# Placing the routing weights of two token groups back to back in front of two up tiles

### What is the reference?

```python
def peer(h, w_q, sub_keys, u, v):
    ...
        q = (xb @ w_q).reshape(tb, PEER_HEADS, 2, PEER_KEY_DIM)
        sc = jnp.einsum('thpk,hpnk->thpn', q, sub_keys).astype(jnp.float32)
        s1, i1 = lax.top_k(sc[:, :, 0], PEER_TOPK)
        s2, i2 = lax.top_k(sc[:, :, 1], PEER_TOPK)
        cand = (s1[..., :, None] + s2[..., None, :]).reshape(tb, PEER_HEADS, PEER_TOPK * PEER_TOPK)
        cidx = (i1[..., :, None] * PEER_NKEYS + i2[..., None, :]).reshape(tb, PEER_HEADS, PEER_TOPK * PEER_TOPK)
        top_s, pos = lax.top_k(cand, PEER_TOPK)
        idx = jnp.take_along_axis(cidx, pos, axis=-1)
        gw = jax.nn.softmax(top_s, axis=-1).astype(xb.dtype)
        act = jax.nn.gelu(jnp.einsum('td,thkd->thk', xb, u[idx]), approximate=False)
        return jnp.einsum('thk,thkd->td', act * gw, v[idx])
...
def reference(x, ...):
    for i in range(DEPTH):
        ...
        x = x + token_mixer(h, ...)
        x = x + peer(rmsnorm(x, norm_ffn[i]), peer_wq[i], peer_keys[i], peer_u[i], peer_v[i])
    return rmsnorm(x, norm_final)
```

### Which lines change?

Two groups are placed in a row ahead of each pair of tiles: place, place, tile, tile in place of place, tile, place, tile. The one-hots have 16 slots, 8 of them in `SQ`, and VectorE weighs two groups in a row and then writes the one-hots of two. The banks of the weights stay two, and ScalarE's program is not touched.

```diff
-        O2 = OH[:, :, 0:OW]
-        O1 = OH[:, :, OW:OW + 2 * P]
+        OHX = SQ[:, :, :].rearrange("p t n -> p (t n)").bitcast(F16)[:, 0:8 * (OW + 2 * P)].rearrange(
+            "p (s n) -> p s n", s=8)
+        O2 = [OH[:, k, 0:OW] for k in range(8)] + [OHX[:, k, 0:OW] for k in range(8)]
+        O1 = [OH[:, k, OW:OW + 2 * P] for k in range(8)] + [OHX[:, k, OW:OW + 2 * P] for k in range(8)]
...
-                            o = bank[6 + g][:, i * P:(i + 1) * P]
+                            o = bank[6 + g % 2][:, i * P:(i + 1) * P]
...
                     with pe.Fori(1, HK // SLOTS) as r:
-                        for s in range(SLOTS):
-                            if s % 2 == 0:
-                                pe.wait_ge(L.gelu_done, r * 2 + (HK // 2 + s // 2 - 1))
-                            pe.wait_ge(L.o_ready, r * SLOTS + (s + 1))
-                            pe.wait_ge(L.w_used, r * SLOTS + (s - 1))
-                            place(s % 2)
-                            experts_in(s, r * SLOTS + (HK + s + 1))
+                        for s in range(0, SLOTS, 2):
+                            pe.wait_ge(L.gelu_done, r * 2 + (HK // 2 + s // 2 - 1))
+                            for e in range(2):
+                                pe.wait_ge(L.o_ready, r * SLOTS + (s + e + 1))
+                                pe.wait_ge(L.w_used, r * SLOTS + (s + e - 1))
+                                place(s + e)
+                            for e in range(2):
+                                experts_in(s + e, r * SLOTS + (HK + s + e + 1))
...
-                            t, slot = 4 * g + i, g % 2 * 4 + i
+                            t, slot = 4 * g + i, g % 4 * 4 + i
...
                     one_hot(0)
+                    one_hot(1)
                     for k in range(SLOTS * TURN_ROUND + 4, SLOTS * TURN_ROUND + 8):
                         fold(k)
-                    one_hot(1)
+                    one_hot(2)
+                    one_hot(3)
...
-                    for g in range(GROUPS):
-                        weigh(g)
-                        if g + 2 < GROUPS:
-                            one_hot(g + 2)
-                        if g % 2 == 1 and g >= 5:
-                            weigh_pair((g - 5) // 2)
+                    for q in range(GROUPS // 2):
+                        weigh(2 * q)
+                        weigh(2 * q + 1)
+                        for g in (2 * q + 4, 2 * q + 5):
+                            if g < GROUPS:
+                                one_hot(g)
+                        if q >= 2:
+                            weigh_pair(q - 2)
```

More of the change, by code:

```diff
@@ L945, in place @@
                         for i in range(4):
-                            o = bank[6 + g][:, i * P:(i + 1) * P]
+                            o = bank[6 + g % 2][:, i * P:(i + 1) * P]
                             for a in range(2):
-                                mm = nc.tensor.matmul(o, O2[:, 4 * g + i, 0:P], O1[:, 4 * g + i, a * P:(a + 1) * P],
+                                mm = nc.tensor.matmul(o, O2[4 * g + i][:, 0:P], O1[4 * g + i][:, a * P:(a + 1) * P],
                                                       start=(a == 0), stop=(a == 1))
@@ L985, in _ @@
                     rounds_wide(TURN_ROUND, HK // SLOTS)
-                    for s in range(SLOTS):
-                        if s % 2 == 0:
[L989 to L992, removed]
-                        place(s % 2)
-                        experts_in(s, HK + s + 1)
-                    with pe.Fori(1, HK // SLOTS) as r:
-                        for s in range(SLOTS):
-                            if s % 2 == 0:
-                                pe.wait_ge(L.gelu_done, r * 2 + (HK // 2 + s // 2 - 1))
-                            pe.wait_ge(L.o_ready, r * SLOTS + (s + 1))
-                            pe.wait_ge(L.w_used, r * SLOTS + (s - 1))
-                            place(s % 2)
-                            experts_in(s, r * SLOTS + (HK + s + 1))
+                    for s in range(0, SLOTS, 2):
+                        pe.wait_ge(L.folded, N_WIDE - 1 + s // 2)
+                        for e in range(2):
+                            pe.wait_ge(L.o_ready, s + e + 1)
+                            if s:
+                                pe.wait_ge(L.w_used, s + e - 1)
+                            place(s + e)
+                        for e in range(2):
+                            experts_in(s + e, HK + s + e + 1)
+                    with pe.Fori(1, HK // SLOTS) as r:
+                        for s in range(0, SLOTS, 2):
+                            pe.wait_ge(L.gelu_done, r * 2 + (HK // 2 + s // 2 - 1))
+                            for e in range(2):
+                                pe.wait_ge(L.o_ready, r * SLOTS + (s + e + 1))
+                                pe.wait_ge(L.w_used, r * SLOTS + (s + e - 1))
+                                place(s + e)
+                            for e in range(2):
+                                experts_in(s + e, r * SLOTS + (HK + s + e + 1))
                     def experts_out(s, ready, first=False, last=False):
@@ L1875, in one_hot @@
                         for i in range(4):
-                            t, slot = 4 * g + i, g % 2 * 4 + i
-                            V.tensor_scalar(O2[:, slot, 0:3 * IC].rearrange("p (a b) -> p a b", a=3), iota3[:, :, 0:IC],
+                            t, slot = 4 * g + i, g % 4 * 4 + i
+                            V.tensor_scalar(O2[slot][:, 0:3 * IC].rearrange("p (a b) -> p a b", a=3), iota3[:, :, 0:IC],
                                             slotT[:, 1, t:t + 1], None, ALU.is_equal)
                             parts = PS[:, 2 + t // P, 0:2 * P].rearrange("p (a n) -> p a n", a=2)[:, :, t % P]
-                            ins = V.scalar_tensor_tensor(out=O1[:, slot, :].rearrange("p (a n) -> p a n", a=2),
+                            ins = V.scalar_tensor_tensor(out=O1[slot].rearrange("p (a n) -> p a n", a=2),
                                                          in0=bc(iota1, 1, 2), scalar=slotT[:, 0, t:t + 1],
```

### What did one profiled run look like?

The page is one execution under the profiler, slowest core; times in us unless marked ns, Lnnn a source line. Parts: engine busy times, 40 slices in busy tenths (PEclk is TensorE's granted clock), DMA queues, the critical chain, the costliest instruction groups (busy, mean ns, idle before and its releaser), DMA issues.

```text
span 1961.0 us, 39380 instructions
## 1 busy us (share of the span) xinstructions
PE 1935.7 (99%) x13126; PEld 1750.7 (89%) x13126; DVE 1186.3 (60%) x2802; ACT 961.2 (49%) x1521; POOL 1242.2 (63%) x624
## 2 busy tenths in 40 slices
PE   9999999999999999999999999999999999999998
PEld 9888899899999888888898889998999998888886
DVE  4654499368898444444456536983688974444444
ACT  5644445444444444444555544454444444444444
POOL 6446688877776555555474476888777765555553
PEclk9999999999999999999999999999999999999999
DMA  6524555554444666655545245555444445555553
GB/s 217 179 91 145 187 182 176 190 172 156 155 155 156 196 193 192 195 192 194 187 142 185 87 152 186 183 181 189 165 157 152 158 163 192 195 193 193 192 192 135
DMA packets 93245, 338.48 MB, mean 173 GB/s; under 512 B 10353, under 2 KB 10737, under 8 KB 93169
## 3 DMA queue, kind: packets, MB, share of 16 engines
q1 hardware_dynamic: 93168, 337.54, 51.4%
HBM read 336.45 MB, written 1.05 MB: 172 GB/s over the span
## 4 chain that ended last, share of the span: by engine, by line
PE 95%; DVE 2%; ACT 1%; DMA 1%; issue 0%; SPq 0%; DVEq 0%
PE PS L1011 35%; PE PS L934 11%; PE PS L935 10%; PE PS L939 10%; PE PS L896 8%; PE PS L574 6%; PE PS L901 4%; PE PS L948 3%; PE PS L835 2%; DMA ring<-stream 1%; PE PS L559 1%; PE PS L541 1%; PE PS L564 1%; PE PS L560 1%; PE PS L613 1%; PE PS L921 0%
## 5 line engine op out<-in xcount | busy, mean ns | idle before, releaser
L478 POOL TENSOR_TENSOR WL<-ring,WH 128x1024 fp32r<-128x1024 f32 x360 | 867.8, 2412 | 383.0 <-ACT WH L1265 198.4
L1265 ACT CAST WH<-ring 128x1024 fp32r<-128x1024 f32 x512 | 538.2, 1051 | 753.5 <-PE PS L1011 329.7
L508 POOL TENSOR_TENSOR HX<-G,HX 128x256 fp32r<-128x256 f32 x256 | 372.2, 1454 | 320.2 <-ACT HX L1389 320.2
L1938 DVE TENSOR_TENSOR WL<-ring,WH 128x1024 fp32r<-128x1024 f32 x248 | 303.9, 1225 | 370.9 <-ACT WH L1265 370.9
L1011 PE MATMUL PS<-WH,HX 128*128 128x512 f32 x2048 | 506.4, 389 | 0.0
L1011 PEld LDWEIGHTS PS<-WH,HX 128*128 128x128 f32 x2048 | 384.2, 188 | 80.0 <-POOL HX L508 0.5
L934 PE MATMUL PS<-HX,WH 128*128 128x256 f32 x1664 | 418.1, 289 | 0.0
L935 PE MATMUL PS<-HX,WH 128*128 128x256 f32 x1664 | 407.7, 283 | 0.0
L935 PEld LDWEIGHTS PS<-HX,WH 128*128 128x128 f32 x1664 | 319.0, 192 | 0.0
L934 PEld LDWEIGHTS PS<-HX,WH 128*128 128x128 f32 x1664 | 317.9, 191 | 0.0
L1011 PE MATMUL PS<-WL,HX 128*128 128x512 f32 x1024 | 274.0, 389 | 0.0
(11 more groups left out here) (244 smaller groups left out, 1877.6 us busy)
## 6 DMA issues: line engine op xcount, KB each, us to landing
ring<-stream SPq DMA_DIRECT2D x636, 512.0 KB, 3.3
X<-x_t SPq DMA_DIRECT2D x4, 256.0 KB, 3.6
out_t<-X SPq DMA_DIRECT2D x2, 512.0 KB, 2.7
CN<-consts SPq DMA_DIRECT2D x1, 851.0 KB, 9.4
WF<-last SPq DMA_DIRECT2D x1, 512.0 KB, 10.1
PR<-params SPq DMA_DIRECT2D x2, 239.0 KB, 4.5
CN<-consts SPq DMA_DIRECT2D x1, 64.0 KB, 4.0
```

The costliest lines, as they stand in the source:

```text
L478: nc.gpsimd.tensor_tensor(WL[:, b, :], ring[:, slot, :], WH[:, b, :].bitcast(F32), ALU.subtract).then_inc(done, 1)
L508: nc.gpsimd.tensor_tensor(GL[:, s, :], G[:, tile, :], GH[:, s, :].bitcast(F32), ALU.subtract).then_inc(L.gl_ready, 1)
L1265: nc.scalar.copy(WH[:, b, :], ring[:, slot, :]).then_inc(L.hi_ready, 1)
L1938: V.tensor_tensor(WL[:, s % 2, :], ring[:, (U0 + s) % SLOTS, :], WH[:, s % 2, :].bitcast(F32), ALU.subtract).then_inc(L.vlo_ready, 1)
```

### How long did it take before?

| what | value |
| --- | --- |
| measured time, median of 3 | 1962.82 us (1962.61 to 1963.25) |
| span of the profiled execution | 1961.0 us |
| TensorE matmul busy | 1935.7 us, 99% of the span |
| VectorE, ScalarE, GpSimd busy | 60%, 49%, 63% |
| share of TensorE in the chain that ended last | 95% |
| placements (line 948) | 1024 matmuls, 79.9 us busy, 3% of the chain |
| granted TensorE clock | 9 tenths or more in all 40 slices |
| start of one placement to start of the next (512.24 to 515.63) | 3.39 us |

### What happened to the run time?

Run time stayed within half a per cent, up by 0.45%.

| kernel | median | lowest to highest |
| --- | --- | --- |
| before | 1962.73 us | 1962.28 to 1963.25 |
| after | 1971.36 us | 1970.89 to 1971.84 |

The ratio is 1.0045, with a 95% interval of 1.0034 to 1.0055: 8.63 us slower.

What follows compares the result with a forecast made beforehand. TensorE was taken to bound the kernel, with 95% of the chain of waits. A 13.0 us wait less 5.1 us of dropped f16/f32 seams gave 7.9 us more: 1970.5 us, range 1962 to 1977 us.

Steps and rivals of the forecast that it cites:

- new wait: TensorE, second placement of each pair: waits for ScalarE to free the odd group's bank; 62 x 0.21 = 13.0 us more.
- hand-over: From the end of ScalarE's keep to TensorE's second placement: estimated 0.10 to 0.16 us, part of each pair's wait.
- The seams: TensorE, between f16 placements and f32 tiles: pairing drops one 0.08 us switch per pair, 64 x 0.08 = 5.1 us less.
- What was set aside rightly: Casts, low parts, one-hots and Gelu: keep over a microsecond of slack per pair or move off the path.
- The other side: Hand-over nearly free, keep hidden behind the first placement, only seams count: 1958 us; faster by over 0.2% had chance 0.12.

### Why was the prediction right?

The prediction was 1970.5 us, in a range of 1962 to 1977, as the sum of a new wait of 13.0 us and 5.1 us saved; measured were 1971.36 us, 8.63 us above the kernel before, where the sum was 7.9.

**The main cause: TensorE waits, in the middle of each pair, for a PSUM bank that ScalarE frees too late.** There are two banks for the weights. The second placement of a pair goes into the bank of the odd group before, and ScalarE copies that group out only after the cast of the next tile, which itself waits for the high products of the tile that TensorE has just run. So the copy's end is tied to TensorE's own progress. In the middle of the stage it comes 0.10 us after TensorE could begin the second placement (512.19 against 512.09), and TensorE begins 0.11 us behind it. With the copy moved ahead of that cast and nothing else touched, the kernel took 1958.85 us in place of 1971.36; with four banks in turn and the copy left where it was, 1958.45. These are 4.05 and 4.45 us below the kernel before that ran beside them (1962.90), where the change was 8.63 us above its own (1962.73): the wait costs 12.7 to 13.1 us. With the odd copy made twice the kernel took 1982.85 us, 19.95 us above the kernel before, 11.3 us more than the change: TensorE pays for the length of this copy in every pair.

**The size of the wait.** It was taken as 0.3 us at the first pairs, 0.1 us at the last and 0.21 us in the mean, for all 32 pairs of each layer but the first: 62 x 0.21 = 13.0 us. It came from the copy's length (0.38 to 0.18 us), its start 0.24 us behind the first placement's, the 0.43 us that the first placement needs, and a hand-over from ScalarE to TensorE of 0.10 to 0.16 us. The trace after has 0.30 us at the first, 0.21 us in the middle and 0.11 us at the last pairs. In the mean of layer 1 a pair took 6.922 us (414.13 to 628.70, 31 steps), against 6.717 us with the copy moved ahead; 62 times that difference of 0.205 us is 12.7 us.

In part this closeness was luck. Only the 0.16 us of the hand-over had a row behind it, GpSimd's start after a cast, and the sum went by a figure near the low end, for which no row was named. With 0.16 us the mean would have been 0.25 us and the term 15.5 us. From the copy's end to TensorE's next weight load the trace after shows 0.11 us.

**The seams.** The prediction gave each change from f32 to f16 work and back (a seam) 0.08 us, and half of the 128 seams were to go: 5.1 us. Where nothing waits, a pair takes 6.717 us in the mean in place of 2 x 3.390 us before, so it saves 0.063 us, 64 times 4.0 us, and the two kernels without the wait were 4.05 and 4.45 us below the kernel before. This term was too large by 0.7 to 1.1 us. The seam itself was nearly right: by the means it is 0.075 us (3.390 us for a tile with a placement, less 2.88 us for one without and 0.435 us for the eight matmuls). But sixteen matmuls in a row take 0.884 us and not twice 0.435, and that gives 0.014 us of it back in each pair. The wait of 12.7 to 13.1 us lies from 0.3 us below to 0.1 us above its forecast, so most of the distance from 7.9 to 8.63 us is this term.

**What was set aside rightly.** Moving ScalarE's copy in the kernel with single placements gave 1963.07 us against 1962.90 for the kernel before beside it: before the change this copy had a tile's time to spare, and its place in ScalarE's order was free. The one-hots in 16 slots and VectorE's new order are in the kernel with the copy moved ahead too, and at 1958.85 us it is faster than before, so they are not the cost.

**The other side.** The prediction's strongest way to a faster kernel, 1958 us if only the seams counted, is within 1 us of what both kernels without the wait came to (1958.85 and 1958.45 us). The pairing itself saves 0.2%; the two banks in ScalarE's old order take back three times as much.

### What carries over to other kernels?

When two uses of a double buffer are moved next to each other, ask what the engine that frees the buffer does just before it frees it: here it waited for the consumer's own last step, so the release could not come early, and a slack of a whole tile became a stall in every pair. The loss can be read ahead from one timeline, as the end of the freeing operation plus a hand-over, less the moment at which the buffer will now be wanted. Moving the freeing operation in front of the one that waits gave the whole of it back, and so did more buffers.

### What did the runs show of the hardware?

VectorE's product of a pair's activations (`weigh_pair`) reads two operands in SBUF. It took 0.44 us in the median before and 0.79 us after, on the same sizes. Before, it mostly ran between two of GpSimd's subtractions; after, it begins while one is still running. The timeline before, near the start and in the middle of the stage:

```profile
434.21 0.18 DVE L1904 TENSOR_TENSOR G<-G,STG 128x32 f32<-128x32 f32 x1
...
515.67 0.39 DVE L1904 TENSOR_TENSOR G<-G,STG 128x224 f32<-128x224 f32 x1
...
516.12 2.40 POOL L478 TENSOR_TENSOR WL<-ring,WH 128x1024 fp32r<-128x1024 f32 x1 [0.99 <-ACT WH L1265]
```

And the timeline after, in the middle of the stage, then near its start and near its end:

```profile
516.20 2.40 POOL L480 TENSOR_TENSOR WL<-ring,WH 128x1024 fp32r<-128x1024 f32 x1 [1.66 <-ACT WH L1269]
...
518.07 0.79 DVE L1908 TENSOR_TENSOR G<-G,STG 128x224 f32<-128x224 f32 x1
...
432.50 2.40 POOL L480 TENSOR_TENSOR WL<-ring,WH 128x1024 fp32r<-128x1024 f32 x1 [1.75 <-ACT WH L1269]
434.26 0.69 DVE L1908 TENSOR_TENSOR G<-G,STG 128x32 f32<-128x32 f32 x1
...
605.79 2.40 POOL L480 TENSOR_TENSOR WL<-ring,WH 128x1024 fp32r<-128x1024 f32 x1 [1.57 <-ACT WH L1269]
...
607.76 0.90 DVE L1908 TENSOR_TENSOR G<-G,STG 128x432 f32<-128x432 f32 x1
```

The product of 224 columns, 0.39 us when alone, ended 0.26 us after GpSimd's end at 518.60. The one of 32 columns, 0.18 us when alone, ended 0.05 us after GpSimd did (434.95 against 434.90), and the one of 432 columns, 0.60 us before, ended 0.47 us after it (608.66 against 608.19). In all three VectorE seems to stand until GpSimd is through and then to do its work, but for 0.13 us of it (0.39 less 0.26, 0.18 less 0.05, 0.60 less 0.47). GpSimd's own 2.40 us did not change there. Near the end of the stage before, the order was the other way: VectorE began first, and GpSimd, which began 0.26 us before VectorE ended, took 2.53 us.

```profile
603.92 0.60 DVE L1904 TENSOR_TENSOR G<-G,STG 128x432 f32<-128x432 f32 x1
...
604.26 2.53 POOL L478 TENSOR_TENSOR WL<-ring,WH 128x1024 fp32r<-128x1024 f32 x1 [0.99 <-ACT WH L1265]
```

The Trainium skill, "SBUF — State Buffer", section "Who interferes with whom", says that a VectorE instruction with two SBUF inputs contends with a GpSimd instruction that reads SBUF. Its section "SBUF: two separate sides" says that whichever of the two starts first keeps the shared ports for the whole instruction and that "the other fully blocks". The trace agrees in both orders, with the times above, but for the 0.13 us.

VectorE's busy time rose by 25.5 us (1186.3 to 1211.8 us) and the end did not move for it: the kernel with the copy moved ahead of the cast has a median of 0.78 us for the same product and is 4.05 us faster than the kernel before.

The f16 matmuls of the placements follow each other at 0.055 us (16 in 0.88 us), and f32 products of 256 columns at 0.12 us (eight together are reported as 1.12 us, one as 0.28 us, so seven steps take 0.84 us). A change from f32 to f16 and back costs 0.075 us more, by the means of the kernel before (3.390 us less 2.88 and 0.435 us). The granted clock was 0.998 of full speed before and after, so it has no part in the difference.
